# Splitting the output projection's columns 512 / 512 / 32 instead of 352 / 352 / 352

### What is the reference?

```python
o = jnp.moveaxis(o, 0, 1).reshape(B, S, N_HEADS * HEAD_DIM)
return o @ w_o, (k, v, ki)          # w_o: 1024 x 1024
...
x = x + gt * out                    # gt: one vector for the prompt, one for each of the 8 samples
```

### Which lines change?

The chunks are named in a list of slices: columns 0 to 511, 512 to 1023, and the 32 sample columns. ScalarE's and VectorE's splits of the activations, the matmuls and the residual updates follow these slices. The update of the first two chunks is one instruction of 512 columns; that of the third is two instructions of 32 columns, without the 320-column one.

```diff
+    COLS = [slice(0, 512), slice(512, SEQ), slice(SEQ, T)]
...
             def output_hi(ch):
-                col = slice(ch * CH, (ch + 1) * CH)
+                col = COLS[ch]
                 act.activation(hhi[:, :, col], c.oT[:, :, col], ACT.Copy).then_inc(o_hi, 1)
...
-                    col, w = slice(ch * CH, (ch + 1) * CH), slice(m * P, (m + 1) * P)
+                    col, w = COLS[ch], slice(m * P, (m + 1) * P)
+                    out = c.ps[:, q, 0:col.stop - col.start]
                     for k in range(KD):
-                        pe.matmul(c.ps[:, q, 0:CH], hi[:, k, w], hhi[:, k, col], start=(k == 0), stop=False)
-                        pe.matmul(c.ps[:, q, 0:CH], lo[:, k, w], hhi[:, k, col], start=False, stop=False)
-                        last = pe.matmul(c.ps[:, q, 0:CH], hi[:, k, w], hlo[:, k, col], start=False, stop=(k == KD - 1))
+                        pe.matmul(out, hi[:, k, w], hhi[:, k, col], start=(k == 0), stop=False)
+                        pe.matmul(out, lo[:, k, w], hhi[:, k, col], start=False, stop=False)
+                        last = pe.matmul(out, hi[:, k, w], hlo[:, k, col], start=False, stop=(k == KD - 1))
                     last.then_inc(ready, 1)
...
             for ch in range(NCH):
-                col = slice(ch * CH, (ch + 1) * CH)
+                col = COLS[ch]
                 dve.wait_ge(o_hi, ch + 1)
                 dve.tensor_tensor(hlo[:, :, col], c.oT[:, :, col], hhi[:, :, col].bitcast(F32), ALU.subtract).then_inc(o_lo, 1)
...
                 m, ch = divmod(n, NCH)
-                residual_add(dve, c, c.ps[:, n % 6, 0:CH], m, ch, 2, tmp[:], (rstep, m + 1), added)
+                gate = c.mod[:, 2, 2 * KD + m, :]
+                if ch < 2:
+                    x = c.xT[:, m, COLS[ch]]
+                    dve.scalar_tensor_tensor(out=x, in0=c.ps[:, n % 6, :], scalar=gate[:, 0:1], in1=x, op0=ALU.mult, op1=ALU.add).then_inc(added, 1)
+                else:
+                    xs = c.xT[:, m, SEQ:T].rearrange("p (b t) -> p b t", t=NT)
+                    dve.tensor_tensor(tmp[:], c.ps[:, n % 6, 0:NS].rearrange("p (b t) -> p b t", t=NT),
+                                      gate[:, 1:1 + NB].unsqueeze(2).to_broadcast([P, NB, NT]), ALU.mult).then_inc(rstep, 1)
+                    dve.wait_ge(rstep, m + 1)
+                    dve.tensor_tensor(xs, xs, tmp[:], ALU.add).then_inc(added, 1)
```

### Where does the old version spend its time?

The page is one execution under the profiler, slowest core; times in us unless marked ns, Lnnn a source line. Parts: engine busy times, 40 slices in busy tenths (PEclk is TensorE's granted clock), DMA queues, the critical chain, the costliest instruction groups (busy, mean ns, idle before and its releaser), DMA issues. The chain is left out here.

```text
span 2587.5 us, 39645 instructions
## 1 busy us (share of the span) xinstructions
PE 2392.4 (92%) x14980; PEld 2062.1 (80%) x14980; DVE 1150.6 (44%) x2605; ACT 670.8 (26%) x1193; POOL 586.4 (23%) x427
## 2 busy tenths in 40 slices
PE   4889999999999998899879976698999999999997
PEld 3679999999999964376535433397999999999995
DVE  6564333333333342678657531325633333333336
ACT  2151111111111042588167641204211111111102
POOL 2203122221122014200056643210221122221211
PEclk8999999999999999999989997799999999999998
DMA  9712111101111033162120019501101111111101
GB/s 403 283 65 82 49 49 49 37 27 49 49 49 49 0 137 109 57 198 90 62 78 18 8 54 310 212 17 49 69 30 49 49 49 49 49 49 49 49 0 67
DMA packets 67699, 206.59 MB, mean 80 GB/s; under 512 B 9588, under 2 KB 31636, under 8 KB 55060
## 3 DMA queue, kind: packets, MB, share of 16 engines
q1 hardware_dynamic: 54256, 179.01, 18.9%
q0 software_dynamic: 7920, 21.22, 2.5%
q10 hardware_dynamic: 5428, 5.12, 0.7%
HBM read 188.52 MB, written 16.13 MB: 79 GB/s over the span
## 5 line engine op out<-in xcount | busy, mean ns | idle before, releaser
L748 PE MATMUL ps<-f_hhi,f_whi 128*128 128x352 f32 x2112 | 682.6, 323 | 4.1 <-DVE f_hlo L295 3.5
L749 PE MATMUL ps<-f_hhi,f_wlo 128*128 128x352 f32 x2112 | 676.7, 320 | 0.0
L750 PE MATMUL ps<-f_hlo,f_whi 128*128 128x352 f32 x2112 | 676.4, 320 | 0.0
L718 POOL TENSOR_TENSOR f_wlo<-f_raw,f_whi 128x2048 fp32r<-128x2048 f32 x62 | 285.3, 4603 | 1225.3 <-ACT f_whi L677 1041.3
L80 DVE SCALAR_TENSOR_TENSOR xT<-ps,mod,xT 128x352 f32<-128x352 f32 (+1 forms) x552 | 313.9, 572 | 206.9 <-PE ps L770 121.7
L748 PEld LDWEIGHTS ps<-f_hhi,f_whi 128*128 128x128 f32 x2112 | 396.1, 188 | 8.3 <-DVE f_hlo L295 6.4
L749 PEld LDWEIGHTS ps<-f_hhi,f_wlo 128*128 128x128 f32 x2112 | 396.8, 188 | 0.0
L750 PEld LDWEIGHTS ps<-f_hlo,f_whi 128*128 128x128 f32 x2112 | 395.8, 187 | 0.0
L768 PE MATMUL ps<-f_ahi,f_whi 128*128 128x352 f32 x1056 | 340.6, 323 | 0.0
L769 PE MATMUL ps<-f_ahi,f_wlo 128*128 128x352 f32 x1056 | 338.4, 320 | 0.0
L770 PE MATMUL ps<-f_alo,f_whi 128*128 128x352 f32 x1056 | 338.2, 320 | 0.0
(11 more groups left out here) (312 smaller groups left out, 2830.6 us busy)
## 6 DMA issues: line engine op xcount, KB each, us to landing
f_raw<-in_ffn SPq DMA_DIRECT2D x66, 1024.0 KB, 4.8
ada_raw<-in_ada SPq DMA_DIRECT2D x18, 2048.0 KB, 12.1
sa_kv<-in_ckv POOLq DMA_DIRECT2D x54, 256.0 KB, 4.7
xT<-in_ada SPq DMA_DIRECT2D x12, 1024.0 KB, 5.7
sa_kv<-in_ckv SPq DMA_DIRECT2D x42, 256.0 KB, 5.0
ai_w<-in_win SPq DMA_DIRECT2D x6, 1024.0 KB, 7.1
xT<-in_ckv SPq DMA_DIRECT2D x23, 256.0 KB, 2.7
xT<-in_xT SPq DMA_DIRECT2D x8, 528.0 KB, 7.6
```

The source lines that it names most:

```text
L718: pool.tensor_tensor(wlo[:, a, :], raw[:, a % 2, :], whi[:, a, :].bitcast(F32), ALU.subtract).then_inc(w_lo, 1)
L748: pe.matmul(c.ps[:, bank, 0:CH], hi[:, k, side, :], hhi[:, k, col], start=(k == 0), stop=False)
L749: pe.matmul(c.ps[:, bank, 0:CH], lo[:, k, side, :], hhi[:, k, col], start=False, stop=False)
L750: last = pe.matmul(c.ps[:, bank, 0:CH], hi[:, k, side, :], hlo[:, k, col], start=False, stop=(k == KD - 1))
```

### How fast was the old version?

| | |
|---|---|
| time, median of 2 runs | 2595.47 us |
| profiled execution, its span | 2587.5 us |
| TensorE matmul busy | 2392.4 us (92%) |
| TensorE weight load busy | 2062.1 us (80%) |
| VectorE busy | 1150.6 us (44%) |
| ScalarE busy | 670.8 us (26%) |
| GpSimd busy | 586.4 us (23%) |
| projection: first to last matmul start | 1676.1 to 1770.3 us |

### What did the forecast say?

TensorE was taken to bound the stage: 88.3 us wide plus 20.9 us narrow make 109.2 against 91.0, start about 1 us later, tail 0.5 us back. Forecast 2611 us, 15 us above 2595.5; range 2599 to 2617.

### What happened to the run time?

The kernel now needs 0.86% more time.

The change made the kernel slower: 2617.84 us (2615.98 and 2619.70) against 2595.47 us, 22.4 us more, a ratio of 1.0086 with a 95% interval of 1.0069 to 1.0103. Timed again beside the kernel before (last experiment), it is 2614.34 us against 2595.85 us, 18.5 us more, 1.0077 (1.0061 to 1.0094).

The account below looks back on a forecast made before the run.

Parts of the forecast that it names:

- The cause: Projection stage, bound by TensorE: 192 matmuls of 32 columns each still need their own 128x128 weight load, which sets their pace.
- The price borrowed from another type: Narrow matmuls: 109 ns each, taken from plain f32 rows of that shape; 192 of them cost 20.9 us.
- The wide price: 384 matmuls of 512 columns: 230 ns each in proportion to columns, 88.3 us in all.
- the fixed part: Wide matmuls: if part of the 158 ns per 352-column matmul is fixed, a microsecond or two less than 88.3 us.
- sum for the stream: All 576 projection matmuls: 109.2 us against 91.0, 18 us longer, or about 16 with the fixed part.
- Start and tail: Projection's ends: larger first VectorE pieces may hold the second group up about 1 us; a 32-column last update gives back 0.5 us.
- the last one, from the sum to the time: Whole kernel: 2611 us taken, 15 us above 2595.5, as the borrowed narrow price may be smaller; range 2599 to 2617.
- the narrow price: 32-column matmuls in the projection: 109 ns each, set by the weight load, said to be possibly smaller.
- the other side: Projection: narrow loads hide behind neighbouring wide matmuls, 32 columns cost 14 ns, nothing is lost and the tail won: 2595 us.

Follow-up runs that it names:

- last experiment: The change itself, unaltered, timed in six more executions beside the kernel before: 2614.34 us against 2595.85 us, 1.0077.

### Why was the prediction right in its cause and short in its size?

- **The cause was right, and it is the cause of the outcome.** Splitting the third chunk off as 32 columns leaves 192 matmuls that each load 128x128 weights and then stream almost nothing. Those 192 cost 111 ns each, 21.4 us with the joins to the wide ones, and the other 384 win only about 2 us (89.1 us against 91.0 for the 576 of 352 columns). With them left out the kernel took 2591.6 us against 2592.7 us for the kernel before: the whole loss is theirs. With only half the weight columns loaded their spacing fell to 58 ns and half the loss went (9.6 us instead of 18.5); with 128 columns streamed instead of 32 the spacing stayed at 112 ns. So the columns of the weight load set the price (the rows that a matmul writes halved with them, and no run sets those apart). The Trainium skill's page "TensorE: Matmul & The Clock Gate", section "LDWEIGHTS (loading the stationary operand)", gives a load's nanoseconds as the weights' columns divided by 1.2, an estimate of 107 ns for 128 and 53 ns for 64; the traces agree within 5 ns.
- **The price borrowed from another type held.** The prediction took 109 ns from an earlier stage's plain f32 matmuls of 32 columns; the rounded f32 type measured 111 ns.
- **The wide price held.** 230 ns in proportion to columns was said, 231 to 232 ns was measured, so the fixed part that might have saved a microsecond or two was not there. The prediction's sum for the stream, 109.2 us against 91.0 us, was 18.2 us longer; the first trace has 19.3 us more from the first to the last matmul, with about 1.6 us of a half-clock spell in it, and the second, without one, 18.3.
- **Start and tail** were given as about 1 us later and 0.5 us back; measured 1.2 us later, 0.9 us back. That the start's size fits is luck, as the reason was another one. The prediction saw the second group of matmuls held up by the activations' low part; after the change TensorE waited for no activations at all, only 14.7 us for the weights' low part. It was the first matmul that came later, because the first of GpSimd's weight splits took 5.62 us instead of 4.52, held up behind VectorE's longer first split.
- **The step that failed is the last one, from the sum to the time.** The terms gave 18.2 + 1 - 0.5, some 18.7 us, or 2614 us. The prediction put 15 us because the narrow price "may be smaller", which no row said, and the price turned out at 111 ns, a little above the 109 that it had taken: the 192 matmuls cost 21.4 us, not less than 20.9. The range ended at 2617 us, only 3 us above the sum, while six executions of the change spread over 8.4 us and eleven of the kernel before over 11.5 us. The prediction had no term for that scatter.
- **What is left of the first timing stays open.** It was 2617.84 us, 22.4 us more; timed again the change cost 18.5 us (2614.34 against 2595.85 us), close to the sum's 18.7. The remaining 3.5 us fit the scatter: the work ahead of the projection, the same code in every run, ended between 1664.8 and 1671.9 us in the seven traces. That it is only scatter is likely, not shown; the intervals are too wide.
- **The way to the other side was closed.** The prediction said that nothing would be lost if the narrow matmuls' loads hid behind wide neighbours. Placed one by one behind wide matmuls, they left a pair at 343 ns, the sum of 232 and 111, and the time at 2615.0 us, 22.2 us over the kernel before. The narrow one's load can hide behind the wide one, but then the wide one's has only the narrow stream to hide behind; two loads hidden behind each wide matmul would have left a pair near 250 ns. The Trainium skill's page "TensorE: Matmul & The Clock Gate", section "Step-by-step: what each phase is for", says that the next tile's weights load while this tile's matmul runs; the trace agrees, with one load ahead and no more.

### What carries over to other kernels?

A chunk of the streamed operand should take at least as long to stream as its weights take to load: here a matmul cost its 111 ns load at 32 and at 128 columns alike, while 352 columns cost 158 ns and 512 cost 231; widths between 128 and 352 were not run. Divide the columns evenly over the chunks that are needed anyway; a remainder chunk pays a full load for every weight tile. When the rows give every term of a sum, forecast the sum, and leave doubt about one price to the range instead of taking it off the middle; and make the range wide enough for the scatter of executions, which two of them 0.6 us apart did not show.

### What did the runs show that was not expected?

- Setting the narrow matmuls between wide ones does not hide their loads: a pair takes 343 ns, the sum of its two prices.
- In one execution of the kernel with narrow and wide matmuls in turn, 1.8 us of idling early in the stage was followed, after about 1 us at full clock, by some 16 us at the lower TensorE clock (0.50 of full, 1.2 GHz), with TensorE busy throughout. A spell of about 3.5 us at that clock came once behind a narrow stretch of the change, with no idling; in the second trace of the change there was none. What set either off stays open.
- VectorE's and GpSimd's splits, both of two operands in SBUF, took turns where their rows overlap: VectorE's third one, 256 columns, is 4.83 us long in the trace, longer than the 4.43 us of its first one with 4096 columns, and ended 0.3 us after the GpSimd split that it overlaps. In the same way GpSimd's first one, unchanged in size, took 5.62 us instead of 4.52 once VectorE's first had grown from 3.09 to 4.43 us and still ran when it started. This is 1.1 us of the later start.
